# Third mixer: who copies the odd head's turned queries and keys out of PSUM

**Trace summary.** One profiled execution on the slowest core, in us unless ns is written; L12 is line 12 of the kernel. 1 busy time (PEld: TensorE's weight loads), 2 busy tenths in 40 slices (PEclk: granted clock), 3 DMA queues, 4 the chain that ended last, 5 costly groups with the idle time before them and its releaser, 6 DMA issues.

```text
span 1246.7 us, 17409 instructions
## 1 busy us (share of the span) xinstructions
PE 1219.2 (98%) x6798; PEld 1045.0 (84%) x6798; DVE 897.9 (72%) x1088; ACT 617.3 (50%) x795; POOL 127.7 (10%) x169
## 2 busy tenths in 40 slices
PE   7999999999999999989999999999999989999998
PEld 7996788888888888967888888888888877888887
DVE  5976777667967777675877776877676775877675
ACT  6765444444643444685534444544434795534442
POOL 4420300000400000340000000100000430000000
PEclk9999999999999999999999999999999999999999
DMA  9882595556565656443555555656554414556530
GB/s 309 252 238 98 123 263 194 182 201 202 180 210 188 200 179 194 167 133 102 182 190 200 180 193 169 198 182 201 185 176 149 135 35 135 186 186 201 180 123 34
DMA packets 156039, 219.36 MB, mean 176 GB/s; under 512 B 6104, under 2 KB 134172, under 8 KB 155852
## 3 DMA queue, kind: packets, MB, share of 16 engines
q1 hardware_dynamic: 153612, 212.28, 52.8%
q0 software_dynamic: 2368, 6.26, 2.1%
HBM read 213.26 MB, written 5.27 MB: 175 GB/s over the span
## 4 chain that ended last, share of the span: by engine, by line
PE 90%; DVE 5%; ACT 3%; issue 1%; POOL 1%; DMA 0%; SPq 0%; DVEq 0%; ACTq 0%; POOLq 0%
PE ps L288 30%; PE ps L292 15%; PE ps L262 13%; PE ps L263 13%; PE ps L264 13%; PE ps L677 1%; PE ps L702 1%; PE ps L690 1%; ACT h_both L504 1%; DVE w_lo L238 1%; DVE arena L782 1%; ACT w_hi L231 0%; DMA raw<-in_w_mem_kv 0%; DVE h_both L513 0%; PE ps L449 0%
## 5 line engine op out<-in xcount | busy, mean ns | idle before, releaser
L231 ACT CAST w_hi<-raw 128x2048 fp32r<-128x2048 f32 (+3 forms) x198 | 375.5, 1899 | 399.2 <-PE ps L292 270.3
L238 DVE TENSOR_TENSOR w_lo<-raw,w_hi 128x2048 fp32r<-128x2048 f32 (+3 forms) x197 | 449.6, 2284 | 152.6 <-ACT w_hi L231 150.5
L288 PE MATMUL ps<-h_both,w_hi 128*128 128x512 f32 x1664 | 402.3, 391 | 1.4 <-DVE h_both L513 1.4
L288 PEld LDWEIGHTS ps<-h_both,w_hi 128*128 128x128 f32 x1664 | 308.8, 188 | 66.6 <-issue 3.2
L292 PEld LDWEIGHTS ps<-h_both,w_lo 128*128 128x128 f32 x1664 | 216.1, 191 | 8.1
L292 PE MATMUL ps<-h_both,w_lo 128*128 128x256 f32 x1664 | 222.2, 283 | 0.0
L262 PE MATMUL ps<-w_hi,act_hi 128*128 128x512 f32 x500 | 195.9, 392 | 1.1 <-DVE act_lo L1985 0.7
L263 PE MATMUL ps<-w_lo,act_hi 128*128 128x512 f32 x500 | 195.2, 390 | 0.0
L264 PE MATMUL ps<-w_hi,act_lo 128*128 128x512 f32 x500 | 194.5, 389 | 0.0
L317 DVE TENSOR_REDUCE arena<-ps 128x512 f32<-128x1024 f32 x104 | 127.3, 1224 | 81.4 <-PE ps L292 80.7
L262 PEld LDWEIGHTS ps<-w_hi,act_hi 128*128 128x128 f32 x500 | 94.1, 188 | 20.7 <-DVE act_lo L1985 1.1
(11 more groups left out here) (252 smaller groups left out, 1055.7 us busy)
## 6 DMA issues: line engine op xcount, KB each, us to landing
raw<-in_ffn_wg SPq DMA_DIRECT2D x44, 1024.0 KB, 5.3
raw<-in_ffn_wu SPq DMA_DIRECT2D x44, 1024.0 KB, 5.3
raw<-in_ffn_wd SPq DMA_DIRECT2D x44, 1024.0 KB, 4.9
raw<-in_w_ff SPq DMA_DIRECT2D x32, 1024.0 KB, 5.4
raw<-in_a_w_in SPq DMA_DIRECT2D x5, 1024.0 KB, 5.3
raw<-in_w_in SPq DMA_DIRECT2D x4, 1024.0 KB, 7.5
raw<-in_w_out SPq DMA_DIRECT2D x4, 1024.0 KB, 7.0
raw<-in_a_w_out SPq DMA_DIRECT2D x4, 1024.0 KB, 5.0
```

The costliest lines, as they stand in the source:

```text
L231: nc.scalar.copy(w_hi[:, place(b), 0:n], raw[:, b % RAW, 0:n]).then_inc(hi_ready, 1)
L238: nc.vector.tensor_tensor(w_lo[:, place(b), 0:n], raw[:, b % RAW, 0:n], w_hi[:, place(b), 0:n].bitcast(F32), ALU.subtract).then_inc(lo_rea ...
L288: nc.tensor.matmul(ps[:, bank + f, :], hi[:, k, f * P:(f + 1) * P], h_both[:, k, :, :].rearrange("p a b -> p (a b)"), start=k == 0, stop=F ...
```

**Old kernel.**

| | us |
|---|---|
| median of 3 runs | 1248.69 (1248.62 to 1248.90) |
| span of the profiled execution, first to last instruction | 1246.7 |
| what lies around that span, against the median | 1.99 |
| PE busy | 1219.2 |
| DVE busy | 897.9 |
| ACT busy | 617.3 |
| POOL busy | 127.7 |

**Reference program.**

```python
def latent_attention(h, pos, ...):
    c_q, c_kv, k_rope = jnp.split(h @ w_in, [256, 256 + 128], axis=-1)
    q = (rmsnorm_2(c_q, q_norm) @ w_uq).reshape(B, S, 16, 96)
    kv = (rmsnorm_2(c_kv, kv_norm) @ w_ukv).reshape(B, S, 16, 64 + 64)
    k_nope, v = jnp.split(kv, [64], axis=-1)
    k = jnp.concatenate([k_nope, broadcast(k_rope)], axis=-1)      # 96 wide
    q, k = rmsnorm_2(q, q_gain), rmsnorm_2(k, k_gain)
    q, k = rope on the last 32 of each
    for each block of 128 queries and each head:
        s = where(key <= query, (q @ k.T) * 96 ** -0.5, -1e30)
        o = softmax(s) @ v
    return o.reshape(B, S, 16 * 64) @ w_out
```

**Modification.** ScalarE keeps the copies of heads 0 and 1 (before the loop) and of all even heads. For the odd heads 3, 5, ... 15, seven in all, VectorE makes one instruction that reads the whole 96 x 512 block from PSUM and multiplies its halves by the two columns, which lie side by side in `keep` and are broadcast. In VectorE's step n it stands right behind the maxima of pair n and is for head 2n + 3, the odd head of pair n + 1. Since two engines now raise `qk_out`, it becomes two semaphores, one for even and one for odd heads, and TensorE waits for both ahead of a pair's scores.

```diff
-        def attention_vector(heads, between=None):
+        def attention_vector(heads, between=None, behind=None):
...
                     for h in pairs[n]:
                         max_vector(h)
+                if behind:
+                    behind(n)
                 if n >= 4:
                     out_vector(pairs[n - 4][1])
...
+        qkb_cols = keep[0:QK, 512:514]
...
-        qk_out = sem("qk_out")
+        qk_out = [sem(f"qk_out{n}") for n in range(2)]
...
-                nc.tensor.wait_ge(qk_out, h + 1)
+                nc.tensor.wait_ge(qk_out[h % 2], h // 2 + 1)
...
-                nc.tensor.wait_ge(qk_out, h - 1)
+                nc.tensor.wait_ge(qk_out[h % 2], h // 2)
...
+        def turned_qk_vector(h):
+            if h >= BH:
+                return
+            nc.vector.wait_ge(qk_psum, h + 1)
+            nc.vector.wait_ge(scores_psum, E_B + h - 1)
+            nc.vector.tensor_tensor(qk_t[:, h % 2, :].rearrange("p (b t) -> p b t", b=2), ps[0:QK, 6 + h % 2, :].rearrange("p (b t) -> p b t", b=2),
+                                    qkb_cols.unsqueeze(2).to_broadcast([QK, 2, TOK]), ALU.mult).then_inc(qk_out[h % 2], 1)
...
                     turned_qk_scalar(2 * n + 2)
-                    turned_qk_scalar(2 * n + 3)
...
-                attention_vector(heads_b, between_vector)
+                attention_vector(heads_b, between_vector, lambda n: turned_qk_vector(2 * n + 3))
```

More of the change, by code:

```diff
@@ L1115, in turned_qk_scalar @@
             nc.scalar.activation(qk_t[:, h % 2, 0:TOK], ps[0:QK, 6 + h % 2, 0:TOK], ACT.Copy, scale=qb_col)
-            nc.scalar.activation(qk_t[:, h % 2, TOK:2 * TOK], ps[0:QK, 6 + h % 2, TOK:2 * TOK], ACT.Copy, scale=kb_col).then_inc(qk_out, 1)
+            nc.scalar.activation(qk_t[:, h % 2, TOK:2 * TOK], ps[0:QK, 6 + h % 2, TOK:2 * TOK], ACT.Copy, scale=kb_col).then_inc(qk_out[h % 2], 1)
+        def turned_qk_vector(h):
[5 more added lines that the diff above has]
+                                    qkb_cols.unsqueeze(2).to_broadcast([QK, 2, TOK]), ALU.mult).then_inc(qk_out[h % 2], 1)
         def rope_queries(engine, then, tiles, h0, h1, buffers, done):
```

**Forecast.** Bound: ScalarE's copies up to the second distance, then a TensorE-VectorE ring through the maxima. With d = 0.66, 7d - 1.33 gives +3.3 us: span 1246.7 to 1250.0, plus 1.99 around it, 1252.0 us; range 1251.0 to 1253.0.

**Outcome.** Change in run time: +0.24%.

The changed kernel takes 1251.97 us (median of 11 runs, 1251.83 to 1252.19) against 1248.95 for the kernel before (11 runs, 1248.62 to 1249.68): ratio 1.0024, 95% interval 1.0016 to 1.0032, slower. The profiled execution spans 1250.1 us, 3.4 more than before, and took 1252.07.

A forecast was written before the change was run, and what follows sets the result against it.

The forecast's parts named there:

- The ring of TensorE and VectorE from pair 2 on: From pair 2 on, scores wait for VectorE's maxima, not ScalarE's copies; 4.42 us a pair before the change.
- d: Time one VectorE copy adds between a pair's last accumulator read and the next scores; 0.66 us, bounds 0.53 and 0.80.
- 7 x 0.69 - 1.33: Delay of the last scores, forecast as 7d - 1.33 over all pairs; +3.3 us with d = 0.66.
- Scores of pair 1: They start later by d - 0.24, 0.42 us, waiting for VectorE's copy after pair 0's last accumulator read.
- the second distance: Scores of pair 1 to pair 2: set by maxima instead of four ScalarE copies; d - 1.09, so -0.43 us from 3.73.
- the third: Distance from scores of pair 2 to those of pair 3: 4.39 us before, longer by d.
- the later ones: Distances up to the scores of pairs 4 to 7: longer by d each, four times, 5.08 us instead of 4.42.
- Nothing given back: Behind the last pair's scores TensorE is otherwise full, so a start 3.3 us later is an end 3.3 us later.
- Rival A (cheap copy): VectorE's copy is cheap enough to vanish in noise: d about 0.53, +2.4 us, 1251.1 us; chance 0.17.
- B (ScalarE the bound): ScalarE's queue sets the 4.42 us a pair; relief lets it fall to 3.91, -2.5 us, 1246.2 us; chance 0.04.
- C (VectorE late at pair 2): VectorE uses up 0.5 us spare ahead of pair 2's maxima; 0.5 to 1 us later once, 1252.7 us; chance 0.05.
- D (the clock): TensorE's clock falls to 1.2 GHz as its busy share drops to 77%; +11 us for four pairs, 1263 us; chance 0.02.

The follow-up runs named there:

- the last two kernels: Against the kernel before: next pair's transposes ahead of scores, VectorE copying heads 11, 13, 15 (1245.63 us) or odd heads 9 to 15 (1244.98 us) ahead of the maxima.

**Why the prediction was right.**

The time on record, 1252.0, stands beside 1251.97. The mechanism and the sum were right; that they meet within 0.1 us is luck in part. The forecast put 1.99 us around the span, from one span of before and the median of three runs. The changed kernel happens to have 1.95 there, while the kernel before has 2.4 as a rule; with its median of 11 runs as the base, +3.3 would have given 1252.3. By its steps:

- *The ring of TensorE and VectorE from pair 2 on.* Shown: taking ScalarE's work away leaves 4.42, adding to VectorE between maxima and scores lengthens it by 0.66 for the first copy and 0.59 to 0.61 for the second.
- *d = 0.66, from 0.62 to 0.70.* It was 0.69. The copy itself was 0.68, as L1985's row had it; of the two latencies seen, 0.06 and 0.14, the longer one applied. With 0.69 the sum is 7 x 0.69 - 1.33 = 3.5 against 3.44 measured at the last scores. The forecast +3.3 was 0.1 low there, and 0.3 high against the medians' +3.0, for what changed outside the span. Two small slips stand in the prediction's arithmetic: seven times 0.03 is 0.21 and not below 0.2, and d = 0.80 gives +4.3, where the forecast with its chance ends at +4.2.
- *The pairs.* Scores of pair 1 at +0.48 (0.42 forecast), the second distance 3.35 (3.30), the third 5.08 (5.05), the later ones 5.08 (5.08). The last agree so well because two misses cancel: d was 0.03 too small, and the maxima came 0.03 sooner behind the scores. For the second distance the forecast named ScalarE and head 5's transposes as what else could set it, but not TensorE's own work. The kernel without copies shows that this takes 3.16, so the gain of head 5 could never have been more than 0.57; the copy ended just late enough to hide the omission.
- *Nothing given back.* TensorE's only waits for another engine behind the last pair are still that ring's last (1.2 us for 0.5) and the 0.3 us of L288.
- *Rival A (cheap copy)* falls with d = 0.69. *B (ScalarE the bound)* falls with the kernel without copies; but with a shorter ring ScalarE's queue did set two distances, 4.09 and 4.20. *C (VectorE late at pair 2)* did not come: 0.82 us were left where 0.5 were forecast, in part as the quarter block took 0.68 at its new time and not the 0.87 carried over. *D (the clock)* did not come in the change, at 3.88 of 5.09 us, and did with one copy more, at 3.88 of 5.69. Its price was put at 2.8 a pair; one fall cost 1.66, as it covered only part of a pair.

Not settled: how much further TensorE's waits could have grown before its clock fell, between the change and the doubled copies; what makes the time around the span differ by 0.4 us; and the 0.65 us between the last two kernels.

**What to carry to other kernels.**

An engine that is nearly full need not be the one waited for, and relief for it is then worth nothing: look at which release comes last ahead of the work on the path, here 0.81 us behind ScalarE's. The same engine's idle time is worth something only on the side where it lies: a copy of 0.69 us cost 0.66 a pair behind the maxima and nothing ahead of them, with its input ready. Before that, look at how far the next bound is: when the ring was shortened, ScalarE's queue, worth nothing before, cost 0.6 us. Shorten the ring first, by moving out of it what is not needed there, and divide the side work after that, by what is full in each stretch.

**What the runs showed of the hardware beyond what was expected.**

TensorE's clock was nearer to a fall than the profile before tells. With 3.88 us of work (3.91 before) in a period of 5.69 us instead of 4.42, it went to its lower level three times within 30 us, for 1.66 us of delay in each of the first two, and with 4.53 us of work in the same period it stayed at 1.00: work without use made the kernel 4.2 us faster. How soon TensorE starts behind a VectorE result depends on both sides. Scores started 0.05 after the end of an accumulator read the earlier trace rows and 0.14 after that of the copy; behind the same copy the first transpose of the next head started after 0.06 (1014.84 less 1014.10 and 0.68). The runs do not show why.
